# A two-layer decoder trunk with an expert-retrieval FFN: the work beside the expert stream split by engine and re-ordered

## Chip, cores, metric

The kernel runs on one core of one Trainium2 chip. The metric is device microseconds of one execution. The three timed runs of the kernel before took 1700.14, 1714.75 and 1719.7 us (median 1714.75).

## What is computed

The input is 256 tokens of width 1024, in float32. Layer 0 mixes tokens with 8 heads of block attention (at 256 tokens this is plain causal attention) and 8 heads of forgetting attention; layer 1 uses 16 query heads over 2 key/value heads with a window of 128 and sinks. After each mixer comes a PEER FFN: every token picks, for each of 8 heads, 16 of 16384 experts, and applies them as single neurons.

```python
for l in range(DEPTH):                      # DEPTH = 2
    h = rms_norm(x, attn_norm[l])
    x = x + (even_mixer if l % 2 == 0 else odd_mixer)(h, ...)
    h = rms_norm(x, ffn_norm[l])
    x = x + peer_ffn(h, peer_w_query[l], peer_sub_keys[l], peer_down[l], peer_up[l])
# peer_ffn, for each token:
q = (h @ w_query).reshape(8, 2, 64);  s = q . sub_keys        # 8 heads, 2 halves, 128 keys
s1, i1 = top_k(s[:, 0], 16);  s2, i2 = top_k(s[:, 1], 16)
top_s, pos = top_k(s1[:, None] + s2[None, :], 16);  idx = i1 * 128 + i2 at pos
w = softmax(top_s) * gelu(h . expert_down[idx])
out = sum over 8 * 16 experts of w * expert_up[idx]
```

## The kernel before

**Stages.** `STAGES` holds four stages, each one layer for one tile of 128 tokens: 0 is (layer 0, tile 0), 1 is (layer 0, tile 1), 2 and 3 are layer 1. The tokens are the partitions. A stage has a *front* (norm, projections, attention, output projection, query projection, top-k) and an *expert stream* of 128 *slots*, one for each (head, rank). The front of stage 0 is the prelude (`prelude`); the front of stage f = 1, 2, 3 runs beside the expert stream of stage f - 1 (`beside(s)` with f = s + 1); beside the stream of stage 3 there is no front.

**One slot.** For slot n: GpSimd gathers one row of 8 KB per token (down and up vector side by side, 1 MB in all) by an indirect DMA into buffer n % 12 of `rows` (RING = 12; L508). VectorE multiplies the down half with `h_ffn` and sums (`dot`, L1030). ScalarE takes the GELU of four dots at a time (`gelu`, L641), VectorE multiplies by the gates (`weigh`, L1024), ScalarE writes a 128x128 diagonal matrix of the weights (`diag`, L648; DIAGS = 4 buffers), and TensorE multiplies it with the up half into two PSUM banks (`up`, L802, four matmul instructions in the trace for one slot), accumulating over the stage. The gather of slot n + 12 waits for `up_done` of slot n.

**Order.** There is no planner: `SCHEDULE` is one list, written out by hand. Each engine walks it in order and does its own part of every entry; semaphores do the rest. At the entry "slot n" TensorE does `up(n)`, ScalarE `diag(n)` and then `gelu(n + LEAD)`, VectorE `dot(n + LEAD)` and then `weigh` (LEAD = 5). Front entries follow the slot that they are put at. One entry such as `("attn", s, i)` has parts on three engines: TensorE does the scores of head i (L741), the transposes of head i - 1 (L749) and P times V of head i - 2 (L759); VectorE the mask and row maximum of head i (L966); ScalarE the copy of the transposed probabilities of head i - 1 (L516) and then exp of head i (L609).

**Banks.** TensorE's projections use the two banks `mm`, everything short (transposes, scores) the two banks `tp`; uses of a pair alternate in the order of `SCHEDULE` (`bank_uses`).

**Norm.** `sq` sums squares and takes the root on ScalarE, `rs` the reciprocal on VectorE, `rd` (L569) writes a diagonal matrix of it, `tu` (L707) multiplies x with that matrix, so transposing and scaling x in one, and `te` (L903) copies it out with the gains.

**Weights.** The prelude's weights are loaded whole, in 2 MB chunks, six of them into the space of `rows`; the later fronts load halves of 1 MB into two alternating places, each load waiting until the place's last use is done (`loads`, `wait_place`, L488). All are issued on SyncE's queue.

**Top-k.** Each head's top-k is six parts on VectorE, two slots apart, starting at slot 12h - 26 of its stage (`topk_start`); its last part writes `ids` (L879), for which the gathers of that head wait.

Of the kernel before, what the change touches and what calls it, by code (L numbers as in the profile page):

```python
# [54 lines left out]
LEAD = 5  # L55
BATCH = 4
DOTS = 16
DIAGS = 4
# [27 lines left out]
def topk_start(h):  # L86

    return 12 * h - 26


def prelude():

    o = [("sq", 0, 1), ("rs", 0, 1), ("rd", 0, 1), ("tu", 0, 1), ("te", 0, 1)]
    for c in (0, 1):
        o += [("mm", ("proj", 0, c), 0, 8), ("ev", 0, c), ("hs", 0, c), ("hq", 0, c), ("hm", 0, c)]
    o += [("ro", 0), ("mm", ("proj", 0, 2), 0, 8), ("ev", 0, 2), ("mm", ("proj", 0, 7), 0, 8), ("fz", 0), ("fe", 0), ("fl", 0)]
    o += [("mm", ("proj", 0, 3), 0, 8), ("ev", 0, 3)] + [("qk", 0, g) for g in (0, 1, 4, 5)]
    o += [("hs", 0, 3), ("hq", 0, 3), ("hm", 0, 3), ("sq", 1, 1), ("rs", 1, 1), ("rd", 1, 1)]
    for i in range(10):
        o += [("attn", 0, i, 0, 8)]  # L100
        if i < 8:
            o += [("mm", ("proj", 0, 4 + i // 4), 2 * (i % 4), 2 * (i % 4) + 2)]
        if i == 3:
            o += [("ev", 0, 4), ("hs", 0, 4), ("hq", 0, 4), ("hm", 0, 4), ("dc", 0)]
    o += [("ev", 0, 5)] + [("qk", 0, g) for g in (2, 6, 3, 7)] + [("no", 0, 0)]
    for i in range(10):
        o += [("attn", 0, 8 + i, 8, 16)]
        if i == 0:
            o += [("at", 0, 0)]
        if i < 8:  # L110
            o += [("mm", ("proj", 0, 6), i, i + 1)]
        if i == 7:
            o += [("ev", 0, 6), ("ga", 0)]
        if i >= 8:
            o += [("mm", ("out", 0, i - 8), 0, 4)]
    o += [("no", 0, 1), ("ng", 0), ("at", 0, 1), ("mm", ("out", 0, 0), 4, 8), ("xr", 0, 0), ("mm", ("out", 0, 1), 4, 8),
# [3 lines left out]
    o += [("tk", 0, 0, part) for part in range(6)] + [("ge", 0, 0)]  # L120
    o += [("tu", 1, 1), ("te", 1, 1)]
    o += [("tk", 0, 1, part) for part in range(6)] + [("ge", 0, 1), ("gm", 0, 0), ("gm", 0, 1)]
    o += [("lead", m) for m in range(BATCH)]
    for c in (4, 5, 6, 7):
        o += [("mm", ("proj", 1, c), 0, 8)] + ([("ev", 1, c)] if c < 7 else [("fz", 1)])
        if c == 4:
            o += [("hs", 1, c), ("hq", 1, c), ("hm", 1, c)]
    o += [("fe", 1), ("fl", 1)] + [("lead", m) for m in range(BATCH, LEAD)]
    return o


def beside(s):

# [5 lines left out]
    def chunk(use, k, each, after):  # L139
        for n in range(0, KT, each):  # L140
            put(k, ("mm", use, n, n + each))
            k += 1
        for name in after:
            put(k, *name)
            k += 1
        return k

    def heads_of(f, c):
        return [[("ev", f, c)], [("hs", f, c)], [("hq", f, c)], [("hm", f, c)]]

# [21 lines left out]
    put(127, ("sc", f, 2), ("se", f, 2))  # L172
    if f == 1:
        k = chunk(("proj", 1, 0), 1, 1, heads_of(1, 0)) - 4
        k = chunk(("proj", 1, 1), k, 1, heads_of(1, 1) + [[("ro", 1)]]) - 5
        k = chunk(("proj", 1, 3), k, 1, heads_of(1, 3)) - 4
        chunk(("proj", 1, 2), k, 1, [[("ev", 1, 2)]])
        put(22, ("dc", 1), ("ga", 1))
        for n, g in enumerate((0, 4, 1, 5)):
            put(26 + n, ("qk", 1, g))  # L180
        for n, g in enumerate((2, 6, 3, 7)):
            put(30 + n, ("qk", 1, g))
        a = 35
    else:
        put(3, ("sq", f, 1))
        put(4, ("rs", f, 1), ("rd", f, 1))
        put(5, ("tu", f, 1))
        put(6, ("te", f, 1))
        k = chunk(("proj", f, 0), 7, 1, heads_of(f, 0)) - 4
        k = chunk(("proj", f, 1), k, 1, heads_of(f, 1)) - 4  # L190
        k = chunk(("proj", f, 2), k, 2, heads_of(f, 2) + [[("ro", f)]])
        for g in range(5):
            put(k + g, ("qk", f, g))
        a = k + 5
# [12 lines left out]
    put(k + 3, ("tu", f, 2))
    put(k + 4, ("te", f, 2))
    put(k + 5, ("hf", f))
    chunk(("wq", f, 0), k + 4, 1, [[("ev", f, "wq0")], [("pq", f, 0)], [("sc", f, 0), ("se", f, 0)]])  # L210
    chunk(("wq", f, 1), k + 12, 1, [[("ev", f, "wq1")], [("pq", f, 2)], [("pq", f, 3)]])
    put(k + 15, ("pq", f, 1))
    put(k + 16, ("sc", f, 1), ("se", f, 1))
# [15 lines left out]


def bank_uses():

    chunks, short = [], []
    for step in SCHEDULE:
        name = step[0]
        if name == "mm" and step[2] == 0:
            chunks.append(step[1])
        elif name in ("tu", "at"):
            short += [(name, *step[1:], i) for i in range(2 if name == "tu" else 1)]
        elif name in ("dc", "qk", "pq", "sc"):  # L240
            short.append(step)
        elif name == "attn":
            _, s, i, first, end = step
            if i < end:
                short.append(("S", s, i))
            if first <= i - 1 < end:
                short.append(("PT", s, i - 1))
# [3 lines left out]
class Banks:  # L251
# [8 lines left out]

    def freed(self, use):
# [831 lines left out]
```

## Time and profile before

| | |
|---|---|
| median of three runs | 1714.75 us |
| the profiled execution, its own time | 1717.23 us |
| its span, first to last instruction | 1715.3 us |
| granted TensorE clock, mean | 0.937 |
| TensorE matmul busy | 1396.8 us (81%) |
| VectorE busy | 1017.7 us (59%) |
| ScalarE busy | 498.0 us (29%) |
| DMA moved | 609.74 MB, of which 536.90 MB in the gathers |
| first gather issued | 146.86 us |

The profile page is one execution. Busy time is by engine; "PEclk" is the clock granted to TensorE, as a share of 2.4 GHz; the DMA line is the mean busy share of the core's 16 DMA engines in 40 slices of 42.9 us each.

### The profile page before, as it was taken

How to read it: one execution, taken by the hardware profiler on the slowest of the kernel's cores; microseconds unless marked ns; L12 is line 12 of the kernel's file. 1: busy time of each engine (PE TensorE's matmuls, PEld its weight loads, DVE VectorE, ACT ScalarE, POOL GpSimd, SP SyncE). 2: the span in 40 equal slices, each digit the busy share in tenths (PEclk: the TensorE clock that was granted, in tenths of full speed). 3: DMA queues.
4: the chain of work that ended last, by engine and by line, in shares of the span. 5: the costliest groups of instructions: out<-in, count | busy, mean ns of one | idle time of the engine just before them, and what ended most of it. 6: DMA issues, size and time to landing. Idle time of an engine off the chain costs nothing.

```text
span 1715.3 us, 12346 instructions
## 1 busy us (share of the span) xinstructions
PE 1396.8 (81%) x3530; PEld 626.0 (36%) x3530; DVE 1017.7 (59%) x2672; ACT 498.0 (29%) x1190; POOL 569.1 (33%) x516
## 2 busy tenths in 40 slices
PE   7788887788888787777889887777998877787787
PEld 3344433344343333333344343333443332233232
DVE  2125667447445786666545786555744777776543
ACT  2422232433212233443222233334321222222111
POOL 0002232223344442333343443322442544444441
PEclk9799899989999998999999999999999999999998
DMA  9705899868999999988999999977899999999995
GB/s 347 257 1 212 301 413 350 306 231 321 409 413 392 420 417 379 401 299 290 414 414 398 420 418 403 369 254 259 347 413 393 398 420 421 419 420 419 420 420 219
DMA packets 111251, 609.74 MB, mean 355 GB/s; under 512 B 10576, under 2 KB 12880, under 8 KB 45520
## 3 DMA queue, kind: packets, MB, share of 16 engines
q0 software_dynamic: 73728, 536.90, 78.5%
q1 hardware_dynamic: 36736, 71.34, 11.5%
q10 hardware_dynamic: 720, 0.71, 0.1%
q8 instruction: 29, 0.48, 0.1%
q14 instruction: 38, 0.31, 0.0%
HBM read 607.87 MB, written 1.05 MB: 355 GB/s over the span
## 4 chain that ended last, share of the span: by engine, by line
PE 58%; DMA 21%; ACT 10%; issue 6%; DVE 5%; POOL 0%; ACTq 0%; DVEq 0%; POOLq 0%
PE even L802 25%; DMA rows<-experts,ids 19%; PE mm L686 14%; PE odd L802 13%; ACT diags L648 3%; DVE rows L1030 2%; DMA weights<-w_in 2%; PE tp L741 2%; ACT probs L609 1%; PE tp L749 1%; ACT L609 1%; PE tp L707 1%; ACT L633 1%; PE tp L790 1%; ACT probs_t L516 1%
## 5 line engine op out<-in xcount | busy, mean ns | idle before, releaser
L508 POOL DMA_INDIRECT rows<-experts,ids x512 | 568.9, 1111 | 1114.1 <-PE even L802 529.1
L1030 DVE SCALAR_TENSOR_TENSOR rows<-rows,h_ffn 128x1024 f32<-128x1024 f32 x512 | 623.5, 1225 | 246.7 <-DMA rows<-experts,ids 242.9
L802 PE MATMUL even<-rows,diags 128*128 128x512 f32 x1024 | 518.9, 643 | 102.4 <-ACT diags L648 102.0
L802 PE MATMUL odd<-rows,diags 128*128 128x512 f32 x1024 | 499.1, 630 | 118.9 <-ACT diags L648 118.7
L802 PEld LDWEIGHTS odd<-rows,diags 128*128 128x128 f32 x1024 | 194.9, 198 | 391.9 <-issue 206.5
L802 PEld LDWEIGHTS even<-rows,diags 128*128 128x128 f32 x1024 | 199.7, 203 | 356.7 <-issue 219.0
L648 ACT ACTIVATE diags<-cst,w_now 128x128 f32<-128x128 f32 x512 | 184.2, 392 | 226.6 <-DVE w_now L1024 153.1
L686 PE MATMUL mm<-weights,act_t 128*128 128x512 f32 (+1 forms) x208 | 106.5, 602 | 39.8 <-issue 27.6
L641 ACT ACTIVATE gelus<-dots 128x4 f32<-128x4 f32 x128 | 26.1, 204 | 369.9 <-DVE rows L1030 369.5
L686 PE MATMUL mm<-weights,h_ffn 128*128 128x512 f32 x176 | 93.5, 620 | 21.7 <-issue 18.5
L516 ACT COPY probs_t<-tp 128x128 f32<-128x128 f32 (+1 forms) x64 | 20.4, 319 | 192.9 <-PE tp L749 189.8
L641 ACT ACT_TABLE_LOAD x59 | 75.7, 1283 | 1.0
L686 PE MATMUL mm<-rows,act_t 128*128 128x512 f32 x128 | 69.2, 695 | 1.8 <-DVE act_t L903 1.8
L686 PEld LDWEIGHTS mm<-weights,act_t 128*128 128x128 f32 x208 | 39.9, 202 | 83.4 <-issue 68.3
L966 DVE CUSTOM_DVE_ANT_0 probs<-tp,cst,neg_sink 128x128 f32<-128x128 f32 (+1 forms) x32 | 13.4, 417 | 85.2 <-PE tp L741 85.2
L686 PEld LDWEIGHTS mm<-weights,h_ffn 128*128 128x128 f32 x176 | 34.8, 202 | 68.9 <-issue 63.6
L966 DVE CUSTOM_DVE_ANT_0 probs<-tp,cst 128x128 f32<-128x128 f32 (+1 forms) x32 | 11.3, 357 | 76.4 <-PE tp L741 76.4
L1024 DVE TENSOR_TENSOR w_now<-gelus,gates 128x4 f32<-128x4 f32 x128 | 20.3, 159 | 54.0 <-ACT gelus L641 54.0
L910 DVE TENSOR_REDUCE head_ss<-squares 128x8 f32<-128x512 f32 (+1 forms) x14 | 8.8, 629 | 63.1 <-ACT squares L543 63.0
L516 ACT COPY q_t<-tp 64x512 f32<-64x512 f32 (+1 forms) x32 | 18.3, 579 | 92.3 <-PE tp L780 60.4
L1030 DVE DVE_READ_ACCUMULATOR rows<-rows,h_ffn 128x1 f32 x512 | 42.1, 82 | 0.0
L741 PEld LDWEIGHTS tp<-k_t,q_t 64*128 64x128 f32 (+1 forms) x128 | 21.4, 197 | 48.9 <-issue 46.4
(124 smaller groups left out, 951.3 us busy)
## 6 DMA issues: line engine op xcount, KB each, us to landing
weights<-w_in SPq DMA_DIRECT2D x16, 1024.0 KB, 15.9
rows<-w_in SPq DMA_DIRECT2D x6, 2048.0 KB, 16.4
weights<-w_out SPq DMA_DIRECT2D x12, 1024.0 KB, 16.2
weights<-w_query SPq DMA_DIRECT2D x12, 1024.0 KB, 16.6
rows<-experts,ids POOLq DMA_INDIRECT x512, 12.3
rows<-w_out SPq DMA_DIRECT2D x2, 2048.0 KB, 20.8
rows<-w_query SPq DMA_DIRECT2D x2, 2048.0 KB, 21.4
weights<-w_in SPq DMA_DIRECT2D x1, 2048.0 KB, 22.2
```

Source lines behind the costliest of these rows:

```text
L508: pool.indirect_dma_start(out=rows[:, n % RING, :], out_offset=None, in_=experts, in_offset=bass.IndirectOffsetOnAxis(ap=ids[:, n:n + 1], ...
L516: nc.scalar.copy(dst, src).then_inc(banks.freed(use), 1)
L609: nc.scalar.activation(probs[:, i % 2, 0:nkeys], probs[:, i % 2, 0:nkeys], ACT.Exp, scale=-1.0, bias=neg_max[:, i:i + 1], accum_out=row_su ...
L633: nc.scalar.activation(best_v[:, h % 2, :], best_v[:, h % 2, :], ACT.Exp, bias=neg_best[:, h % 2:h % 2 + 1], accum_out=g_sum[:, h % 2:h % ...
L641: nc.scalar.activation(gelus[:, a:a + BATCH], dots[:, a:a + BATCH], ACT.Gelu).then_inc(gelu_done, 1)
L648: nc.scalar.activation(diags[:, n % DIAGS, :], ident, ACT.Copy, scale=w_now[:, n % DOTS:n % DOTS + 1]).then_inc(diag_ready, 1)
L686: ins = nc.tensor.matmul(mm.bank(use)[:, 0:w], tokens[:, k, :], place_at[place_of[load, first]][:, k - first, 0:w], start=(k == 0), stop=( ...
L741: nc.tensor.matmul(tp.bank(use)[:, 0:nkeys], q_t[0:width, i, :], k_t[0:width, kj, 0:nkeys], start=True, stop=True).then_inc(tp_full, 1)
L802: ins = nc.tensor.matmul(pairs[s % 2][c][:, :], diags[:, n % DIAGS, :], rows[:, n % RING, D + CW * c:D + CW * c + CW], start=(j == 0), sto ...
L966: nc.vector.tensor_tensor_reduce(out=probs[:, j % 2, 0:nkeys], in0=tp.bank(use)[:, 0:nkeys], in1=mask, scale=-1.0, scalar=neg_sink[:, j:j ...
L1024: nc.vector.tensor_tensor(w_now[:, a:a + BATCH], gelus[:, a:a + BATCH], gates[:, BATCH * b:BATCH * b + BATCH], ALU.mult).then_inc(w_ready, 1)
L1030: nc.vector.scalar_tensor_tensor(part, part, 1.0, h_ffn[:, m // SLOTS % 2, :], ALU.mult, ALU.mult, accum_out=dots[:, m % DOTS:m % DOTS + 1 ...
```

## The change

What it does, in seven parts:

1. **Attention split.** `attn` becomes six entries: `S`, `mx`, `ex`, `pt`, `pc`, `pv`, each on one engine. For the fronts of stages 1 to 3 they are put at slots b, b + 1, b + 1, b + 3, b + 3 and b + 4. `probs` gets a third buffer, and `S` moves to the `mm` banks there. `qk`, `at`, `pq`, `dc` and `se` are split in the same way, the evacuation a slot behind the transposes.
2. **Diagonals a slot ahead.** At slot n ScalarE does `diag(n + 1)` and, every fourth slot, the GELU of the batch that begins at n + 3; six diagonal buffers in place of four. VectorE weighs the batch n + 2 to n + 5 ahead of its dot of that slot.
3. **LEAD** is 7 in place of 5: VectorE does `dot(n + 7)` at slot n.
4. **Norm scale at evacuation.** `rd` and the diagonal matrix go; `tu` is a plain transpose that waits for x alone, and the copies that evacuate the projections multiply by `rstd` (or by its negative, for the gate's exp).
5. **Semaphores** `mm_full` and `tp_full` become one for each bank.
6. **Prelude re-ordered.** The transposes of tile 1 come earlier, a first part of `("proj", 1, 4)` sits inside the query projection of tile 0, whose first chunk is cut into two of 256 columns (`("wq", 0, 0)` and `("wq", 0, 2)`), `hf` moves into the first top-k, and four of the projections that ran between the first gather and slot 0 are spread around it.
7. **Slots.** Top-k starts at 13h - 26, `cl` at slot 4 in place of 2, the first projection of a front at slot 3 or 8 in place of 1 or 7; the two output projections still take one step of eight a slot.

```diff
-LEAD = 5
+LEAD = 7
-DIAGS = 4
+DIAGS = 6
 def topk_start(h):
-    return 12 * h - 26
+    return 13 * h - 26
 def prelude():
-    o = [("sq", 0, 1), ("rs", 0, 1), ("rd", 0, 1), ("tu", 0, 1), ("te", 0, 1)]
...
-          ("xr", 0, 1), ("sq", 0, 2), ("rs", 0, 2), ("rd", 0, 2), ("tu", 0, 2), ("te", 0, 2), ("hf", 0),
-          ("mm", ("wq", 0, 0), 0, 8), ("ev", 0, "wq0"), ("pq", 0, 0), ("sc", 0, 0), ("se", 0, 0), ("pq", 0, 1), ("sc", 0, 1),
-          ("se", 0, 1), ("mm", ("wq", 0, 1), 0, 8), ("ev", 0, "wq1"), ("pq", 0, 2), ("pq", 0, 3)]
-    o += [("tk", 0, 0, part) for part in range(6)] + [("ge", 0, 0)]
-    o += [("tu", 1, 1), ("te", 1, 1)]
-    o += [("tk", 0, 1, part) for part in range(6)] + [("ge", 0, 1), ("gm", 0, 0), ("gm", 0, 1)]
-    o += [("lead", m) for m in range(BATCH)]
-    for c in (4, 5, 6, 7):
-        o += [("mm", ("proj", 1, c), 0, 8)] + ([("ev", 1, c)] if c < 7 else [("fz", 1)])
...
+    o = [("tu", 0, 1, 0), ("tu", 0, 1, 1), ("sq", 0, 1), ("te", 0, 1, 0), ("te", 0, 1, 1), ("rs", 0, 1)]
...
+    o += [mm(("out", 0, 0), 4, 8), ("xr", 0, 0), mm(("out", 0, 1), 4, 6), ("tu", 0, 2, 0), ("te", 0, 2, 0),
+          mm(("out", 0, 1), 6, 8), ("xr", 0, 1), ("sq", 0, 2), ("rs", 0, 2)]
+    kept = ("proj", 1, 4)
+    o += [mm(kept, 0, 2), mm(("wq", 0, 0), 0, 4), ("tu", 0, 2, 1), ("te", 0, 2, 1), mm(("wq", 0, 0), 4, 8), ("ev", 0, "wq0"),
+          mm(kept, 2, 3), ("pq", 0, 0), ("pe", 0, 0), mm(kept, 3, 5), ("sc", 0, 0), ("se", 0, 0), mm(kept, 5, 8), ("ev", 1, 4)]
+    o += [("tk", 0, 0, part) for part in range(4)] + [("hf", 0)] + [("tk", 0, 0, part) for part in range(4, 6)]
+    o += [mm(("wq", 0, 2)), ("ev", 0, "wq2"), ("pq", 0, 1), ("pe", 0, 1), ("sc", 0, 1), ("se", 0, 1)]
+    o += [mm(("wq", 0, 1)), ("ev", 0, "wq1"), ("ge", 0, 0), ("pq", 0, 2), ("pe", 0, 2), ("pq", 0, 3), ("pe", 0, 3), mm(("proj", 1, 5)), ("ev", 1, 5)]
+    o += [("tk", 0, 1, part) for part in range(3)] + [("gm", 0, 0), ("dot", 0), ("dot", 1)]
+    o += [("tk", 0, 1, part) for part in range(3, 5)] + [("dot", 2), ("tk", 0, 1, 5), ("dot", 3), ("gelu", 0)]
+    o += [mm(("proj", 1, 6)), mm(("proj", 1, 7)), ("weigh", 0), ("dot", 4), ("dot", 5), ("ge", 0, 1), ("diag", 0), ("dot", 6), ("ev", 1, 6)]
 def beside(s):
...
-    for i in range(HEADS + 2):
-        put(a + 3 * i // 2, ("attn", f, i, 0, HEADS))
-    put(a + 16, ("no", f, 0))
+    for i in range(HEADS):
+        b = a + 3 * i // 2
+        for after, name in ((0, "S"), (1, "mx"), (1, "ex"), (3, "pt"), (3, "pc"), (4, "pv")):
+            put(b + after, (name, f, i))
+    for i, k in ((0, a + 16), (1, a + 28)):
+        put(k, ("no", f, i), *([("ng", f)] if f == 1 and i else []))
+        put(k + 1, ("at", f, i))
+        put(k + 1, ("ae", f, i))
...
     def wait_full(self, eng, use):
-        eng.wait_ge(self.full, self.number[use] + 1)
+        n = self.number[use]
+        eng.wait_ge(self.full[n % 2], n // 2 + 1)
...
+            def scaled(dst, src, s, which, func=ACT.Copy, scale=None):
+                act.wait_ge(rstd_ready, norm_no[s, which] + 1)
+                return nc.scalar.activation(dst, src, func, scale=rstd(s, which) if scale is None else scale)
...
                 if step[0] == "slot":
-                    diag(step[1])
-                    if step[1] + LEAD < TOTAL:
-                        gelu(step[1] + LEAD)
+                    n = step[1]
+                    if n + 1 < TOTAL:
+                        diag(n + 1)
+                    if (n + 3) % BATCH == 0 and n + 3 < TOTAL:
+                        gelu((n + 3) // BATCH)
...
                 if name == "tu":
-                    which = rest[0]
-                    pe.wait_ge(rdiag_ready, norm_no[s, which] + 1)
+                    which, i = rest
+                    use = ("tu", s, which, i)
+                    if which == 2:
+                        mm.wait_evacuated(pe, ("out", s, i))
...
+                        ins = nc.tensor.transpose(tp.bank(use)[:, k * P:(k + 1) * P],
+                                                  x[:, t, (4 * i + k) * P:(4 * i + k + 1) * P], ident)
...
                 if step[0] == "slot":
-                    if step[1] + LEAD < TOTAL:
-                        dot(step[1] + LEAD)
+                    n = step[1]
+                    if n >= 2 and (n + 2) % BATCH == 0 and n + 2 < TOTAL:
+                        weigh((n + 2) // BATCH)
+                    if n + LEAD < TOTAL:
+                        dot(n + LEAD)
```

## Rows read from the trace of the kernel before

**Rows 1.** The page: busy time by engine; DMA busy tenths in 40 slices.

```profile
PE 1396.8 (81%) x3530; PEld 626.0 (36%) x3530; DVE 1017.7 (59%) x2672; ACT 498.0 (29%) x1190; POOL 569.1 (33%) x516
...
DMA  9705899868999999988999999977899999999995
```

**Rows 2.** Busy time by stretch: span, engines with instruction counts, PEclk, DMA share, GB/s.

```profile
180.00:210.00 30.00, 25.75 (x52) 11.75 (x53) 23.56 (x64) 8.69 (x19) 7.91 (x7) 0.77 0.73 250
...
313.00:419.00 106.00, 83.65 (x247) 42.48 (x247) 63.58 (x196) 39.93 (x101) 28.40 (x28) 0.89 0.74 267
721.00:811.00 90.00, 65.95 (x189) 30.26 (x190) 58.13 (x182) 38.50 (x101) 26.83 (x26) 0.98 0.85 303
1112.00:1216.00 104.00, 80.45 (x238) 37.34 (x237) 60.20 (x184) 40.80 (x100) 25.87 (x26) 0.92 0.73 257
1400.00:1650.00 250.00, 190.96 (x405) 75.87 (x406) 172.39 (x427) 55.43 (x150) 107.30 (x100) 0.97 1.01 420
48.00:86.00 38.00, 30.10 (x76) 14.07 (x77) 6.42 (x29) 14.93 (x38) 0.00 (x0) 0.73 0.73 238
```

**Rows 3.** Waits, 313 to 419 us: total, times, longest.

```profile
POOL rows L508 <- PE even L802: 77.8, 27, 6.4
ACT probs_t L516 <- PE tp L749: 58.6, 16, 5.9
...
PE even L802 <- ACT diags L648: 23.4, 18, 2.3
```

**Rows 4.** Timeline of one slot's hand-over: start, duration, instruction, idle before.

```profile
372.85 0.37 ACT L516 COPY probs_t<-tp 128x256 f32<-128x256 f32 x1 [4.16 <-PE tp L749]
...
373.25 1.28 ACT L609 ACT_TABLE_LOAD   x1
...
374.54 0.51 ACT L609 ACTIVATE probs<-probs,neg_max 128x256 f32<-128x256 f32 x1
...
375.05 0.38 ACT L648 ACTIVATE diags<-cst,w_now 128x128 f32<-128x128 f32 x1
375.48 2.56 PE L802 MATMUL even<-rows,diags 128*128 128x512 f32 x4 [2.33 <-ACT diags L648]
```

**Rows 5.** Timeline: TensorE's part of one attention head, and what follows it.

```profile
385.62 0.60 PE L741 MATMUL tp<-k_t,q_t 66*128 66x256 f32 x2
...
386.83 0.63 PE L771 MATMUL tp<-cst,attended 128*128 128x128 f32 x4
```

**Rows 6.** Chain that ended last, 1330 to 1362 us: start, duration, what.

```profile
1339.37 19.16 PE even L802 x44
```

**Rows 7.** DMA issues: KB each, us from issue to landing (all gathers; the first weight chunk).

```profile
rows<-experts,ids POOLq DMA_INDIRECT x512, 12.3
...
rows<-w_in SPq DMA_DIRECT2D x1, 2048.0 KB, 12.8
```

**Rows 8.** Timeline of the prelude.

```profile
1.18 9.71 SPq L488 DMA_DIRECT2D rows<-w_in  x3
...
15.14 20.84 PE L686 MATMUL mm<-rows,act_t 128*128 128x512 f32 x48 [0.88 <-DVE act_t L903]
...
70.41 0.45 PE L749 MATMUL tp<-cst,probs 128*128 128x128 f32 x1 [4.44 <-DVE aug L941]
...
115.90 0.69 DVE L999 TENSOR_TENSOR x<-x,mm 128x512 f32<-128x512 f32 x1 [2.75 <-PE mm L686]
...
123.97 1.28 DVE L1003 SCALAR_TENSOR_TENSOR h_ffn<-x,rstd,gain_ffn 128x1024 f32<-128x1024 f32 x1
...
133.74 0.63 PE L780 MATMUL tp<-cst,attended 128*64 128x128 f32 x4 [0.75 <-ACT attended L516]
...
136.93 0.29 DVE L830 MAX8 top_v<-scores 128x8 f32<-128x128 f32 x1 [11.68 <-ACT scores L516]
...
146.86 1.07 POOL L508 DMA_INDIRECT rows<-experts,ids  x1 [146.41 <-DVE ids L879]
...
154.03 13.97 PE L686 MATMUL mm<-rows,h_ffn 128*128 128x512 f32 x32 [0.87 <-DVE h_ffn L903]
...
187.24 1.33 POOL L508 DMA_INDIRECT rows<-experts,ids  x1 [16.14 <-PE even L802]
```

More of the change, by code:

```diff
@@ L98, in prelude @@
[L98 to L115, printed above, removed]
@@ L128, in prelude, with mm, heads_of @@
-    o += [("fe", 1), ("fl", 1)] + [("lead", m) for m in range(BATCH, LEAD)]
+    def mm(use, a=0, b=KT):
+        return ("mm", use, a, b)
+    def heads_of(s, c):
+        return [("ev", s, c), ("hs", s, c), ("hq", s, c), ("hm", s, c)]
+    o = [("tu", 0, 1, 0), ("tu", 0, 1, 1), ("sq", 0, 1), ("te", 0, 1, 0), ("te", 0, 1, 1), ("rs", 0, 1)]
+    o += [mm(("proj", 0, 0)), *heads_of(0, 0), mm(("proj", 0, 1)), *heads_of(0, 1), ("ro", 0)]
+    o += [mm(("proj", 0, 2)), ("ev", 0, 2), mm(("proj", 0, 7)), ("fz", 0), ("fe", 0), ("fl", 0), ("sq", 1, 1), ("rs", 1, 1)]
@@ new lines, in prelude @@
+    use = ("proj", 0, 3)
+    o += [mm(use, 0, 4), ("qk", 0, 0), ("qe", 0, 0), ("qk", 0, 4), ("qe", 0, 4), mm(use, 4, 6), ("qk", 0, 1), ("qe", 0, 1),
+          ("qk", 0, 5), ("qe", 0, 5), mm(use, 6, 8), *heads_of(0, 3), ("S", 0, 0), ("mx", 0, 0), ("ex", 0, 0)]
+    companions = [(("proj", 0, c), k) for c in (4, 5) for k in range(KT)]
+    for i in range(1, 8):
+        for use, k in companions[:2]:
+            o += [mm(use, k, k + 1)]
+            if k == KT - 1 and use[2] == 4:
+                o += heads_of(0, 4) + [("dc", 0), ("de", 0)]
+        del companions[:2]
+        o += [("S", 0, i), ("mx", 0, i), ("pt", 0, i - 1), ("ex", 0, i), ("pc", 0, i - 1)]
+        if i >= 2:
+            o += [("pv", 0, i - 2)]
@@ L137, in put, with chunk @@
         at[k].extend(phases)
-    def chunk(use, k, each, after):
+    def chunk(use, k, each):
         for n in range(0, KT, each):
@@ L179, in beside @@
         for n, g in enumerate((0, 4, 1, 5)):
-            put(26 + n, ("qk", 1, g))
+            put(k - 2 + n, ("qk", 1, g))
+            put(k - 1 + n, ("qe", 1, g))
+        k = chunk(("proj", 1, 2), k, 1)
+        put(k, ("ev", 1, 2))
         for n, g in enumerate((2, 6, 3, 7)):
-            put(30 + n, ("qk", 1, g))
-        a = 35
-    else:
[L185 to L194, printed above, removed]
@@ L209, in beside @@
[L209 to L213, printed above, removed]
+            put(fox + n, ("qk", 1, g))
+            put(fox + n + 1, ("qe", 1, g))
+        a = k
+    else:
+        put(6, ("tu", f, 1, 0), ("tu", f, 1, 1), ("sq", f, 1))
+        put(7, ("te", f, 1, 0), ("te", f, 1, 1))
+        put(8, ("rs", f, 1))
+        k = chunk(("proj", f, 0), 8, 1)
+        heads_of(f, 0, k)
+        k = chunk(("proj", f, 1), k, 1)
+        heads_of(f, 1, k)
+        k = chunk(("proj", f, 2), k, 2)
+        k = heads_of(f, 2, k)
+        put(k, ("ro", f))
+        for n, g in enumerate((4, 0, 1, 2, 3)):
+            put(k + 1 + n, ("qk", f, g))
+            put(k + 2 + n, ("qe", f, g))
+        a = k + 4
@@ new lines, in beside @@
+    for i in range(HEADS):
[6 more added lines that the diff above has]
+        put(k + 1, ("ae", f, i))
+    k = a + 30
+    k = chunk(("out", f, 0), k, 1)
+    put(k, ("xr", f, 0))
+    put(k + 1, ("tu", f, 2, 0))
+    put(k + 2, ("te", f, 2, 0))
@@ new lines, in beside @@
+    k = chunk(("out", f, 1), k, 1)
+    put(k, ("xr", f, 1), ("sq", f, 2))
+    put(k + 1, ("tu", f, 2, 1), ("rs", f, 2))
+    put(k + 2, ("te", f, 2, 1))
+    put(k + 3, ("hf", f))
+    k = chunk(("wq", f, 0), k + 2, 1)
+    put(k, ("ev", f, "wq0"))
+    put(k + 1, ("pq", f, 0))
+    put(k + 2, ("pe", f, 0))
+    put(k + 3, ("sc", f, 0), ("pq", f, 1))
+    put(k + 4, ("se", f, 0), ("pe", f, 1))
+    put(k + 5, ("sc", f, 1))
+    put(k + 6, ("se", f, 1))
+    k = chunk(("wq", f, 1), k, 1)
+    put(k, ("ev", f, "wq1"))
@@ L214, in beside @@
+    put(k + 1, ("pq", f, 2))
+    put(k + 2, ("pe", f, 2), ("pq", f, 3))
+    put(k + 3, ("pe", f, 3))
     return at
@@ L237, in bank_uses @@
             chunks.append(step[1])
-        elif name in ("tu", "at"):
-            short += [(name, *step[1:], i) for i in range(2 if name == "tu" else 1)]
-        elif name in ("dc", "qk", "pq", "sc"):
-            short.append(step)
[L242 to L247, printed above, removed]
+        elif name == "S" and step[1]:
+            chunks.append(step)
+        elif name == "pt":
+            short.append(("PT", *step[1:]))
+        elif name in ("tu", "at", "dc", "qk", "pq", "sc", "S"):
+            short.append(step)
     return chunks, short
@@ L259, in bank, with filled @@
         return self.tensors[self.number[use] % 2]
+    def filled(self, use):
+        return self.full[self.number[use] % 2]
     def freed(self, use):
@@ L810, in _ @@
                     up(step[1])
-                elif step[0] not in ("lead", "cl"):
+                elif step[0] in ON_PE:
                     phase(*step)
```

364 lines of the change are left out of this document (187 added, 177 removed).

## The prediction

> **What bounds the kernel now.** I read the page's busy line and DMA line first [rows 1]. TensorE is busy 81% of the span, but the DMA line is at 9 nearly throughout after the first gather, except in three dips and a hole near 100 us. So the expert stream, not an engine, sets most of the time. The table by stretch gives the scale [rows 2]: beside no front (1400 to 1650 us) 100 gathers take 250 us, 2.50 us a slot at 420 GB/s and share 1.01. That is the floor of a slot. In the attention of the three fronts, 28, 26 and 26 gathers take 106, 90 and 104 us, that is 3.79, 3.46 and 4.00 us a slot, at shares of 0.74, 0.85 and 0.73: the DMA engines idle there. The waits say why [rows 3]: GpSimd waits for TensorE's `up` (77.8 us), ScalarE for TensorE's transposes (58.6 us), and TensorE for ScalarE's diagonals (23.4 us). TensorE and ScalarE pass one baton. One hand-over shows it [rows 4]: after the transposes ScalarE copies (0.37), loads a table (1.28), takes exp (0.51) and only then writes the next slot's diagonal (0.38), while TensorE idles 2.33 us. The gather 12 slots on can be issued only after that `up`.
>
> **Attention (split and skewed, diagonals a slot ahead).** The edit adds no arithmetic. It puts `diag(n+1)` in front of slot n's copy and exp, and the copy one slot ahead of its reader, so the 2.6 us of rows 4 lie beside TensorE's next `up`. What is late next? TensorE alone: 44 `up` instructions, 11 slots, in 19.16 us [rows 6], 1.74 a slot; one head from its scores to the end of P times V 1.21 us [rows 5], two heads in three slots, 0.81. Sum 2.55 at full clock, and 2.87 at the 0.89 granted in that stretch. From the other side, TensorE's busy time per slot as it stands is 83.65/28 = 2.99, 65.95/26 = 2.54 and 80.45/26 = 3.09; VectorE's is 63.58/28 = 2.27, 2.24 and 2.32 [rows 2], close behind. The floor is 2.50. I take 2.9 for the fronts of stages 1 and 3 (nearest to 2.87: the clock need not rise) and 2.65 for stage 2, whose heads have 128 keys. Gains: 106 - 28 x 2.9 = 25; 104 - 26 x 2.9 = 29; 90 - 26 x 2.65 = 21; together 75. Bounds: at 2.55 (2.50) it is 35 + 38 + 25 = 98; with half of the excess over TensorE's busy time left, about 35.
>
> ScalarE is not in the sum: it is busy 39.93 us of 106 [rows 2], 1.43 a slot. A table load stands in the trace as 1.28 us with the exp directly behind it [rows 4]. The Trainium skill ("ScalarE: Activation LUTs", What ACT_TABLE_LOAD costs) puts a change of table at about 2.66 us, drain included. By it, at one load in each of two slots, ScalarE would need about 2.1 us a slot, still under 2.9; the row decides, and the sum is the same.
>
> **Prelude up to the first gather.** (a) The first projection starts at 15.14 us behind the norm; its weights were issued at 1.18 and landed 12.8 later [rows 7, 8], at 14.0. Taking the norm off the path gains 1.1, no more. (b) Heads 0 to 7, 48 to 86 us: TensorE is busy 30.10 of 38 at clock 0.73 [rows 2]. The largest stall, 4.44 us [rows 8], stays: the transposes still want the bank that the cumulative sum holds until `hm` is done. I take 2 of the 7.9 idle us; bounds 0 and 14 (all idle gone, clock full). (c) Tile 1's transposes move in front: two groups at 0.63 [rows 8], cost 1.3. (d) From the last residual add (115.90) to the first top-k (136.93) are 21.0 us. New: five steps of 0.87 (13.97/16 [rows 8]) of the kept projection, 4.4; eight half-width steps at half of that, 3.5; three groups of transposes or scores at 0.63, 1.9; three evacuations at 0.69, 2.1; five hand-overs, which I estimate at 0.5 from the 0.75 and 0.87 in the rows, 2.5: 14.4, gain 6.6. `hf` (1.28) now lies inside the first top-k, ahead of `ids`: 5.3 net. Together 1.1 + 2 - 1.3 + 5.3 = 7. Bounds 2 and 19.
>
> **Start of the stream.** The first gather is issued at 146.86, the thirteenth, which needs `up(0)`, at 187.24 [rows 8]: 40.4 us for 12 gathers worth 30 us of DMA, and 180 to 210 us runs at 250 GB/s [rows 2]. In the new order TensorE has behind the first scores some 34 us of work (three kept steps 2.6, half-width chunk 3.5, three whole chunks 21, the rest short pieces), and the first gather comes 11 us into it, so `up(0)` ends about 25 us after the first gather; VectorE's path (second top-k, four dots) needs 17. The DMA then has work all along. Gain: (1 - 250/420) x 30 = 12, less 1 for a stall on the weights of `("proj", 1, 0)`, whose load is issued as late as before relative to its use: 11. Bounds 4 and 14.
>
> **What is added.** VectorE's front pieces now stand behind `dot(k+7)`, not `dot(k+5)`. In a DMA-bound stretch two rows are 5 us; TensorE may wait for such a piece, and the ring covers it. Ten pieces a front (`te`, `hm`, `no`, `xr`, `mx` groups), 30 in all, at 0 to 5 us each, so 0 to 150 us. I take 9, near the lower end, as if two of them were exposed in full: `up(k)` itself needs row k + 4 even now, so TensorE seldom reaches the piece first. Scaling at evacuation, six diagonals, semaphores per bank, top-k at 13h (last ids at slot 75 for a gather issued from slot 100 on): 0, hidden by ScalarE's idle time (66 of 106 us) and, for top-k, by the ring; without that cover some 1 us for each front. The tail is as before: the last batch needs the same dots.
>
> **Sum.** 75 + 7 + 11 - 9 = 84 against the profiled execution's own 1717.2: **1633 us**. Its time is 2.5 above the median of the runs, which is noise here.
>
> **Rivals.**
> 1. *TensorE is a bound of its own.* The granted clock stays where it is (0.89 and 0.92 in two of the stretches [rows 2], a mix of the levels 1.2 and 2.4 GHz), VectorE at 2.3 us a slot leaves little, and a slot stays at 3.4, 3.0 and 3.4: gains 11 + 12 + 16 = 39, with 7 + 5 at the start and 9 added, 42: 1675. For it: TensorE's busy share there is already 0.77 to 0.79. Against: those busy times contain the half-clock stretches that idling brought.
> 2. *The change does not undo the lock-step.* Two `tp` banks shared by transposes of all kinds, and exp waiting for a maximum behind a top-k part and a dot, keep the slot near 3.8. Then only the start gains, 18, less 9: 1708.
> 3. *The wait moves to VectorE (slower).* Ring 12 less LEAD 7 leaves five rows in flight, 12.5 us of DMA at 2.5, against a median landing of 12.3 [rows 7]: exactly at the edge. If TensorE waits the 5 us at most of the 30 hand-overs, 150 us are added and 93 gained: 1774; it decides from 19 exposed ones on (93/5). Against: what was said under the added cost.
> 4. *TensorE is no bound at all.* With the baton gone its work per slot overlaps as the 2.55 at full clock says, the clock rises with the activity, and attention falls to the DMA floor of 2.50: gain 98 in place of 75, 98 + 18 - 9 = 107, time 1610. For it: 11 slots at 1.74 and the stage beside no front [rows 2, 6]. Against: granted 0.89 and VectorE at 2.3. [...]
>
> **Numbers.** Chances: forecast 0.48, spread 1615 to 1660; rival 1 0.25; rival 2 0.07; rival 3 0.09; rival 4 0.11. The range must leave out no more than 2 in 10, so it takes in rivals 1 and 4; with the start terms at their worse ends (16 us) rival 1 reaches 1691, and with them at their better ones (15 us) rival 4 reaches 1595: 1597 to 1695. A change under 1%, 17 us, cannot be told from none: faster takes the forecast, rivals 1 and 4 and a little of rival 2, 0.86; same 0.06; slower 0.08.
>
> **What would show it.** In the new trace: waits of TensorE's `up` for diagonals near 0 in the attention stretches, 2.5 to 2.9 us between gathers, DMA share above 0.85 (rival 2: still 0.75, and ScalarE idle on the transposes before exp). First gather near 140 us, the thirteenth 25 us later. Rival 1: TensorE without idle there but a clock under 0.9. Rival 3: DMA share under 1 in the projection stretches, with TensorE waiting for VectorE's pieces. Wrong it would be if the span outside attention and prelude grew by over 20 us.

## The result

The changed kernel takes 1583.8 us (median of four runs, 1579.0 to 1584.8) against 1712.8 us of the kernel before beside it: ratio 0.926, 95% interval 0.9225 to 0.9294. That is 129 us less. I had forecast 84 us less (1633) in a range of 1597 to 1695: the sign and the place were right, the size was not, and the time lies below the range. In the profiled executions, span 1577.2 us against 1715.3, it is 138 us.

The page of the changed kernel: busy time by engine, granted clock, DMA busy tenths in 40 slices, and the DMA queues (packets, MB, share).

```profile
PE 1342.7 (85%) x3482; PEld 608.3 (39%) x3482; DVE 1023.5 (65%) x2674; ACT 490.3 (31%) x1179; POOL 574.8 (36%) x516
...
PEclk9999989999999999999999999999999989999999
DMA  9905999999999999999999999999999999999995
...
q0 software_dynamic: 73728, 536.90, 83.1%
q1 hardware_dynamic: 36736, 71.34, 12.4%
```

The three dips of the DMA line [rows 1] are gone. From slice 5 to the last but one the DMA engines are busy 90% or more. TensorE's busy time fell by 54 us although it does nearly the same work, while its mean granted clock rose from 0.937 to 0.955: part of what fell is time at the lower clock.

The table by stretch of the changed kernel, with the columns of [rows 2]. The first, third and fourth rows hold the same gathers as the three attention stretches before; the second holds gathers 33 to 47, just ahead of the first; the last has no front beside it.

```profile
281.00:351.00 70.00, 68.64 (x241) 36.48 (x240) 57.95 (x174) 41.96 (x99) 31.59 (x28) 1.00 1.01 418
237.00:281.00 44.00, 42.38 (x123) 19.46 (x121) 36.05 (x93) 18.97 (x39) 17.37 (x15) 1.00 1.01 409
649.00:716.00 67.00, 60.81 (x187) 30.12 (x187) 55.92 (x174) 36.72 (x101) 29.97 (x27) 1.00 1.01 415
1012.00:1080.00 68.00, 67.28 (x234) 34.66 (x234) 58.78 (x175) 39.09 (x99) 28.76 (x26) 1.00 1.00 406
...
1256.00:1509.00 253.00, 195.34 (x409) 76.81 (x408) 179.13 (x457) 55.36 (x150) 107.87 (x100) 0.95 1.01 420
```

In the first row 28 gathers take 70 us where they took 105: 2.5 us a slot, at DMA share 1.01 (0.74 before), 418 GB/s (267) and a granted clock of 1.00 (0.89). TensorE is busy 98% of it. Both limits are met at once.

The waits in that stretch of the changed kernel (total, times, longest), to be laid beside [rows 3]:

```profile
POOL rows L565 <- PE even L862: 39.5, 28, 2.3
ACT probs_t L573 <- PE tp L809: 18.0, 13, 2.5
...
DVE rows L1096 <- DMA rows<-experts,ids: 7.4, 10, 2.0
...
PE even L862 <- ACT diags L703: 1.1, 5, 0.5
```

TensorE's `up` waits for a diagonal in only 1.1 us of the 70 (23.4 of 106 before), ScalarE's wait for transposes is 18.0 us (58.6), and VectorE now waits for rows from the DMA, the sign of the new bound. One stretch of time of the changed kernel shows the order that does it (start, duration, instruction, idle before):

```profile
304.76 0.37 ACT L573 COPY probs_t<-tp 128x256 f32<-128x256 f32 x1 [0.97 <-PE tp L809]
...
305.15 1.28 ACT L661 ACT_TABLE_LOAD   x1
305.23 1.98 PE L862 MATMUL even<-rows,diags 128*128 128x512 f32 x4
...
306.45 0.51 ACT L661 ACTIVATE probs<-probs,neg_max 128x256 f32<-128x256 f32 x1
...
306.95 0.39 ACT L703 ACTIVATE diags<-cst,w_now 128x128 f32<-128x128 f32 x1
...
307.05 0.55 PE L819 MATMUL odd<-v,probs_t 128*128 128x64 f32 x4
...
307.44 1.94 PE L862 MATMUL even<-rows,diags 128*128 128x512 f32 x4
```

These are the copy, table load, exp and diagonal of [rows 4]. But `up` begins at 305.23, with the table load, not after the diagonal; the diagonal of 306.95 is done before the next `up` wants it at 307.44.

Following the issue times of the gathers in both traces, the 136 us between the two last gathers (1682.5 and 1546.25) come from: the first gather, 11.3; gathers 0 to 33, 8.3; 33 to 48, 15.3; the three attention stretches, 105.0 to 69.8, 88.5 to 66.5 and 102.9 to 68.7, together 91; all the rest 10. These are readings of one trace each.

### The profile page after: what moved, and what is told of

Same layout as the page of the kernel before. It is cut to its first block, busy times and chain, and to the rows that moved or that the text cites. A ratio compares the mean times of both kernels' runs of the same rounds, so it can differ in the third digit from the quotient of the medians.

```text
span 1577.2 us, 12300 instructions
## 1 busy us (share of the span) xinstructions
PE 1342.7 (85%) x3482; PEld 608.3 (39%) x3482; DVE 1023.5 (65%) x2674; ACT 490.3 (31%) x1179; POOL 574.8 (36%) x516
## 3 DMA queue, kind: packets, MB, share of 16 engines
q1 hardware_dynamic: 36736, 71.34, 12.4%
## 4 chain that ended last, share of the span: by engine, by line
PE 52%; DMA 35%; DVE 6%; issue 4%; ACT 3%; POOL 0%; SPq 0%; DVEq 0%; ACTq 0%; POOLq 0%
DMA rows<-experts,ids 26%; PE even L862 19%; PE mm L743 15%; PE odd L862 12%; DMA weights<-w_in 5%; DMA weights<-w_query 3%; DVE rows L1096 3%; PE mm L801 1%; PE tp L850 1%; DMA rows<-w_in 1%; ACT diags L703 1%; PE odd L819 1%; PE tp L809 1%; PE tp L790 1%; PE tp L768 0%
## 5 line engine op out<-in xcount | busy, mean ns | idle before, releaser
L862 PE MATMUL even<-rows,diags 128*128 128x512 f32 x1024 | 498.1, 618 | 33.2 <-ACT diags L703 32.9
L862 PEld LDWEIGHTS even<-rows,diags 128*128 128x128 f32 x1024 | 193.4, 196 | 271.6 <-issue 209.8
L743 PE MATMUL mm<-rows,act_t 128*128 128x512 f32 (+1 forms) x144 | 65.6, 605 | 6.9 <-DMA rows<-w_in 5.3
L661 ACT ACTIVATE probs<-probs,neg_max 128x128 f32<-128x128 f32 (+1 forms) x64 | 29.1, 454 | 52.8 <-DVE neg_max L1032 52.5
L743 PEld LDWEIGHTS mm<-rows,act_t 128*128 128x128 f32 x144 | 28.6, 207 | 34.0 <-issue 24.7
L1090 DVE TENSOR_TENSOR w_now<-gelus,gates 128x4 f32<-128x4 f32 x128 | 20.9, 163 | 14.1 <-ACT gelus L696 12.4
## 6 DMA issues: line engine op xcount, KB each, us to landing
weights<-w_out SPq DMA_DIRECT2D x12, 1024.0 KB, 17.4
weights<-w_query SPq DMA_DIRECT2D x12, 1024.0 KB, 17.4
```

The costliest lines, as they stand in the source:

```text
L661: nc.scalar.activation(probs[:, i % 3, 0:nkeys], probs[:, i % 3, 0:nkeys], ACT.Exp, scale=-1.0, bias=neg_max[:, i:i + 1], accum_out=row_su ...
L743: ins = nc.tensor.matmul(mm.bank(use)[:, 0:w], tokens[:, k, :], place_at[place_of[load, first]][:, k - first, first_col:end_col], start=(k ...
L862: ins = nc.tensor.matmul(pairs[s % 2][c][:, :], diags[:, n % DIAGS, :], rows[:, n % RING, D + CW * c:D + CW * c + CW], start=(j == 0), sto ...
L1090: nc.vector.tensor_tensor(w_now[:, a:a + BATCH], gelus[:, a:a + BATCH], gates[:, BATCH * b:BATCH * b + BATCH], ALU.mult).then_inc(w_ready, 1)
```

## The experiments

Theory A: the baton, TensorE waiting for a diagonal that ScalarE writes behind copy, table load and exp, was the whole price of attention, and writing the diagonal a slot ahead takes it away. Rival B: the skew of the attention pieces does.

**Without the diagonals ahead.**

```diff
-                    if n + 1 < TOTAL:
-                        diag(n + 1)
+                    diag(n)
...
-                elif step[0] == "diag":
-                    diag(step[1])
```

> The changed kernel, but ScalarE writes diag(n) at slot n, as before, not diag(n+1). All else stays. Theory A (the hand-over of diagonals was the price of the attention stretches): TensorE waits again behind copy, table load and exp, some 1 us in each of 80 slots: 1650 to 1670 us, and the DMA share in the attention stretches falls to about 0.8. Rival B (the skew of the attention pieces carries the gain): under 10 us slower, 1585 to 1595.

Measured: 1643.8 us, ratio 0.963 (0.956 to 0.971), 60 us over the changed kernel and over the next kernel, which ran on the same chip. That is 6 us less than the least that theory A expected. The stretch of the same 28 gathers in this kernel, and its waits:

```profile
283.00:377.00 94.00, 74.79 (x243) 37.66 (x244) 60.01 (x177) 41.63 (x99) 29.62 (x28) 0.96 0.85 318
```

```profile
POOL rows L565 <- PE even L859: 66.1, 28, 5.9
ACT probs_t L573 <- PE tp L806: 44.0, 16, 5.4
...
PE even L859 <- ACT diags L703: 19.2, 20, 2.3
```

94 us in place of 70; the 20 waits for diagonals are back, 19.2 us of them, and the clock is below 1.00. Rival B falls.

**Without the skew.** The six pieces of heads i, i - 1 and i - 2 in one slot, beside the stream:

```diff
-    for i in range(HEADS):
+    for i in range(HEADS + 2):
...
-        for after, name in ((0, "S"), (1, "mx"), (1, "ex"), (3, "pt"), (3, "pc"), (4, "pv")):
-            put(b + after, (name, f, i))
+        for behind, name in ((0, "S"), (0, "mx"), (1, "pt"), (1, "pc"), (0, "ex"), (2, "pv")):
+            if 0 <= i - behind < HEADS:
+                put(b, (name, f, i - behind))
```

> The changed kernel, but beside the expert stream the six attention pieces of head i, i-1 and i-2 stand in one slot again, as before; diagonals stay a slot ahead. Theory A: under 10 us slower, 1585 to 1595, since the diagonal is written ahead of the pieces. Rival B: TensorE waits for exp and ScalarE for the transposes within the slot, about 0.9 us in each of 80 slots: 1640 to 1660.

Measured: 1583.6 us (1582.0 to 1586.1), ratio 0.927: nothing lost. Its stretch:

```profile
281.00:350.00 69.00, 67.56 (x238) 35.01 (x236) 59.03 (x174) 42.86 (x100) 29.53 (x29) 1.00 1.01 415
```

**Without either.** Both edits above.

> The changed kernel without either: diagonals at their own slot and the attention pieces unskewed beside the stream. What is left of the change is the prelude, LEAD 7, the norm, the banks and the evacuations a slot behind. Both theories: the attention stretches go back to 3.5 to 4 us a slot, some 110 us, 1680 to 1700 us. If it stays under 1650, a third part (evacuations a slot behind, LEAD, the norm) carries much of the gain.

Measured: 1697.5 us (ten runs, 1691.3 to 1705.0), ratio 0.993 (0.989 to 0.996). The 28 gathers take 106 us, as before:

```profile
291.00:397.00 106.00, 82.52 (x242) 41.08 (x242) 60.47 (x177) 42.84 (x100) 29.89 (x28) 0.89 0.73 263
```

So the prelude, the norm at evacuation, LEAD, the semaphores and the split of the other pieces bring 12 us by themselves (6 to 18 by the interval), and none of it in this stretch. The two attention edits overlap: without the diagonal ahead the skew is worth 54 us (1697.5 to 1643.8), with it nothing; the diagonal ahead is worth 114 us without the skew (1697.5 to 1583.6).

**One edit on the kernel before.**

```diff
-                    diag(step[1])
+                    if step[1] == 0:
+                        diag(0)
+                    if step[1] + 1 < TOTAL:
+                        diag(step[1] + 1)
```

> The kernel before with one edit: diag(n+1) at slot n, four diagonal buffers as before. Theory A: most of the attention gain with that alone, 1714 - 80 = 1630 to 1650 us. Rival B: at most a third of it, 1690 to 1710, since TensorE's transposes of head i-1 still follow exp closely.

Measured: 1597.1 us (1596.4 to 1598.8), ratio 0.935 (0.928 to 0.942): 113 us of gain with four lines, the four diagonal buffers of before and no skew. That is more than the 64 to 84 expected. The same 28 gathers:

```profile
298.00:374.00 76.00, 71.72 (x246) 36.84 (x246) 65.18 (x198) 40.48 (x100) 31.32 (x29) 0.98 1.01 416
```

The DMA is at its floor here too. That 28 gathers take 76 us and not 70 is mostly bytes: 76 us at 416 GB/s are 31.6 MB, 70 us at 418 are 29.3, so more of the weights travel in this stretch. The last gather is issued 119 us earlier than before (1563.1 against 1682.5). The three attention stretches give 80 of these (105.0 to 75.8, 88.5 to 69.7, 102.9 to 71.1); the other 39 lie outside them. Some of that is scatter (the kernel before took 1699.5 to 1719.3 us beside this run), but it suggests that the wait for diagonals cost time there too.

**Half gathers.** The next three take the DMA floor away to see what the engines allow. In the changed kernel:

```diff
-                    out=rows[:, n % RING, :], out_offset=None, in_=experts,
+                    out=rows[:, n % RING, 0:D], out_offset=None, in_=experts,
...
-                                           rows[:, n % RING, D + CW * c:D + CW * c + CW],
+                                           rows[:, n % RING, CW * c:CW * c + CW],
...
```

> The changed kernel with gathers of 4 KB per token in place of 8 KB: only the down rows are gathered, and TensorE multiplies the diagonal with those in place of the up rows, so the result is another one and the DMA engines are no bound. It shows what the engines allow. Theory A (the attention stretches are at the DMA floor, TensorE close under it): a slot of attention at 2.4 to 2.6 us in place of 2.5, total 1430 to 1500 us. Rival C (TensorE or VectorE has much room): attention at 2.1 us or less, total under 1400.

Measured, one execution: 1332.8 us. The 28 gathers:

```profile
267.00:337.00 70.00, 69.13 (x246) 37.18 (x246) 58.57 (x176) 41.98 (x100) 31.96 (x29) 1.00 0.71 214
```

Again 70 us, at half the bytes and share 0.71: TensorE alone, busy 99%, needs 2.5 us for a slot of attention of 256 keys. Beside no front a slot takes 1.91 us (100 gathers in 190.7 us), so attention adds 0.6. In the second stretch, with 128 keys, 26 gathers take 59.9 us, 2.3 a slot, and in the third 66.8, 2.6: TensorE and the DMA floor meet only where heads have 256 keys. The total lies under 1400, where only rival C had put it, since the stretches without attention have more room than I had thought; the attention slot was as theory A expected.

**Half gathers, no skew.**

> The same half gathers, with the attention pieces unskewed. If the skew's gain is only hidden by the DMA floor (theory A), it shows here: attention slots 0.3 to 0.8 us longer than with half gathers and skew, total 25 to 60 us more. Rival D (with the diagonal ahead the skew has nothing left to take away): within 5 us.

Measured, one execution: 1337.8 us. The first stretch takes 69.3 us with the skew and without; the other two are longer by 1.3 and 1.9. Rival D holds, at the edge of its 5 us: next to nothing is left for the skew to take away, with the DMA floor or without.

**The kernel before with half gathers.**

> The kernel before with gathers of 4 KB per token: only down rows, which TensorE also uses in place of the up rows, so the result is another one. It takes the DMA floor away and leaves the hand-over between TensorE and ScalarE. Theory A: the attention slots keep their 3.5 to 4.0 us, since they never were at the floor; total near 1333 us of the changed kernel with half gathers plus at least the gain of the full one, 1460 to 1500. Rival F (the before's attention slots were long because gathers landed late): attention slots fall under 3.0 us, total under 1420.

Measured, one execution: 1504.5 us, 172 over the changed kernel with half gathers. The same 28 gathers and their waits:

```profile
300.00:407.00 107.00, 85.05 (x248) 43.16 (x247) 63.63 (x190) 40.06 (x100) 29.48 (x29) 0.87 0.45 135
```

```profile
POOL rows L508 <- PE even L802: 80.4, 28, 6.6
ACT probs_t L516 <- PE tp L749: 59.8, 16, 7.3
...
PE even L802 <- ACT diags L648: 22.0, 17, 2.3
```

107 us at a DMA share of 0.45, where it was 106 at 0.74: late rows had no part in it, rival F falls.

**The lead.** LEAD 5 ran first on another chip than the changed kernel:

```diff
-LEAD = 7
+LEAD = 5
...
-                    if (n + 3) % BATCH == 0 and n + 3 < TOTAL:
-                        gelu((n + 3) // BATCH)
+                    if (n + 2) % BATCH == 0 and n + 2 < TOTAL:
+                        gelu((n + 2) // BATCH)
...
-                    if n >= 2 and (n + 2) % BATCH == 0 and n + 2 < TOTAL:
-                        weigh((n + 2) // BATCH)
+                    if (n + 1) % BATCH == 0 and n + 1 < TOTAL:
+                        weigh((n + 1) // BATCH)
```

> The changed kernel with LEAD 5: VectorE does dot(n+5) at slot n, GELU and weigh come a slot later each. Theory A: the same within 5 us, 1580 to 1590, the two rows are covered by the ring. Rival E (the dots two slots ahead take part in the gain, ScalarE no longer waits in its GELU): 1600 to 1620. Rival 3 of the prediction, the lead costs something: 1570 to 1578.

Measured: 1576.8 us, ratio 0.925 (0.919 to 0.931), which is where rival 3 had put it. LEAD 6, GELU and weigh where the change has them:

> The changed kernel with LEAD 6, GELU and weigh at their places of the change. If the pieces behind the dots are what the lead costs (rival 3 of the prediction in small), it lies between LEAD 5 (1576.8) and LEAD 7 (1583.8): 1578 to 1582. Rival: the later slot of GELU and weigh was what helped at LEAD 5, then 1583 to 1585.

Measured: 1578.5 us, ratio 0.926. Since these differences are of the size of that between chips, the changed kernel and LEAD 5 ran once more, both on one chip:

> The changed kernel itself, beside the next two on one chip. 1580 to 1586.

> LEAD 5 with GELU and weigh a slot later, as before. If the pieces of VectorE behind two more dots cost what the waits show (9.5, 4.1 and 3.4 us less in the run with LEAD 5), 5 to 8 us under the changed kernel; if the difference was one of chips, within 2 us of it.

Measured: 1578.1 (1576.8 to 1585.5) and 1576.7 us (1575.3 to 1578.3), ratios 0.9248 (0.9218 to 0.9278) and 0.9229 (0.9199 to 0.926): no difference that can be told, though the changed kernel itself is 6 us under its time in the first comparison. The two profiled executions took the same 1578.3 us. Yet the waits of TensorE for VectorE changed as expected. First the changed kernel of this comparison, whole execution, then LEAD 5:

```profile
PE tp L768 <- DVE x L1085: 9.5, 2, 5.2
PE tp L790 <- DVE aug L1018: 4.8, 2, 2.6
PE tp L809 <- DVE aug L1006: 4.5, 1, 4.5
PE tp L831 <- DVE attended L1053: 3.4, 2, 2.5
...
PE tp L831 <- DVE attended L1058: 1.5, 1, 1.5
```

```profile
PE tp L809 <- DVE aug L1006: 4.5, 1, 4.5
...
PE tp L790 <- DVE aug L1018: 0.7, 2, 0.4
```

The 4.5 us of L809 stand in both. The other four are 19.2 us with LEAD 7 and 0.7 with LEAD 5. The longest, 5.2 us, is for the stage's closing add (L1085) behind the dots two rows on: just the mechanism of rival 3. It costs nothing that can be measured: from 545 to 550 us of the changed kernel TensorE is busy 1.45 of 5 us, and the DMA share is 1.01.

**The prelude.** All of the change, but its prelude in the old order (in full chunks, norm first, attention in one step, projections ahead of slot 0). First on another chip:

> The changed kernel with the prelude in its old order (norm, projections, attention in one step, query projection in whole chunks, four projections ahead of slot 0). What is lost is what the order of the prelude brings: by my terms 11 us to the first gather and, with the start of the stream, 18 to 25 us in all: 1602 to 1609. Rival: the start's gain is given back in the DMA-bound stretch behind it, only the 11 remain: 1592 to 1596.

Measured: 1585.3 us, ratio 0.930, below what my terms gave and below the rival. Then beside the changed kernel:

> The old order of the prelude with all else of the change. In the trace its first gather is issued 1.5 us later and its last 5 us later: 3 to 6 us over the changed kernel. If the order of the prelude brought what I had forecast for it and the start of the stream without the norm, 15 or more.

Measured: 1587.0 us (1581.0 to 1589.3) against 1578.1, ratio 0.928 (0.925 to 0.931) against 0.9248 (0.9218 to 0.9278): 9 us by the medians, 5 by the ratios, with intervals that overlap: likely a gain of the order, but not shown beyond doubt, and short of the 15 or more that my forecast asked for. Its first gather is issued at 136.63 us against 136.26, the thirteenth at 175.30 against 163.04, the last at 1556.59 against 1545.60. So the order brings slot 0 earlier, not the first gather. That one came 10 us earlier (146.86 before) with the old order too; what is left for it are the norm at evacuation and the split pieces, which no run takes apart. From the last residual add to the first top-k the old order takes 17.4 us and the new one 11.4, but the new one reaches that add 4.3 us later (113.59 against 109.32) and has `hf` ahead of the gather.

**Beyond the change.** The projection weights are read in pieces of 2 KB. Laid out contiguously for each partition:

```diff
-            return m[a * P:b * P, first:first + w].rearrange("(kt p) n -> p kt n", p=P)
+            return m[:, KT * first + a * w:KT * first + b * w].rearrange("p (kt n) -> p kt n", n=w)
...
```

> The changed kernel with the projection weights laid out so that each partition's part of a chunk is contiguous in memory (16 or 8 KB per partition in place of pieces of 2 KB). The bytes are the same. In the changed kernel the weights take 12.4% of 1577 us for 71.3 MB, 2.74 us a MB, the gathers 2.44. Theory A (all after the first gather is DMA time): the weights of the three fronts, 44 MB, become 0.3 us a MB cheaper, 13 us, and the first projection starts up to 1 us earlier: 1568 to 1574. Rival G (weights land early enough, TensorE sets the projection stretches): 1580 to 1584.

Measured: 1566.6 us (1565.5 to 1571.2), ratio 0.9195 (0.914 to 0.925), 12 us under LEAD 6 on the same chip and just under the 1568 to 1574 of theory A. A 1 MB piece of weights lands 9.1 to 9.6 us after its issue in place of 15.4 to 17.0 (medians from 200 to 500 us of each trace), while a gather lands after 14.9 in place of 11.3. The weights' share of the DMA engines is 11.3% of a shorter span in place of 12.4%: 2.48 us a MB in place of 2.74.

The first attention stretch of this run shows something else. First the 28 gathers, then three pieces of that stretch:

```profile
272.00:350.00 78.00, 74.07 (x240) 38.34 (x238) 60.58 (x179) 43.54 (x102) 30.50 (x28) 0.91 0.99 396
...
272.00:277.00 5.00, 2.77 (x7) 1.04 (x6) 1.58 (x4) 2.34 (x5) 1.95 (x2) 0.96 1.02 421
277.00:282.00 5.00, 4.18 (x8) 1.67 (x7) 3.93 (x12) 2.77 (x7) 0.94 (x1) 0.50 1.01 418
...
292.00:297.00 5.00, 5.00 (x19) 2.58 (x18) 2.95 (x11) 1.54 (x4) 2.22 (x3) 1.00 0.83 274
```

The order of work is that of the changed kernel, and TensorE waits for diagonals in 3.9 us of the 78. But one such wait, 2.2 us, fell into the first piece; in the second the clock was at its lower level (0.50), where the four matmuls of an `up` took 3.8 us in place of 2.0, and the DMA share fell to 0.83 a little later. The stretch takes 78 us at a clock of 0.91, where it took 70 at 1.00.

> Both: LEAD 5 and the contiguous weights. If the two gains are of different kinds they add: 1560 to 1568. If the lead only mattered because weights and gathers met at the DMA engines, no more than the better one of the two.

Measured: 1563.0 us (1562.2 to 1566.4), ratio 0.917 (0.912 to 0.922): the fastest kernel of the study. It is 3.6 us under the contiguous weights alone, with runs that overlap (1562.2 to 1566.4 and 1565.5 to 1571.2), so this does not tell whether the two add. Its first attention stretch has a clock of 1.00 and takes 70 us.

## Why the prediction was wrong

**What bounds the kernel before: right.** DMA floor outside attention, baton inside: shown by the half gathers, which left the 106 us of the stretch at 107, and by the one edit that took them to 76. Outside, the picture was too clean, as the 39 us of that edit suggest.

**The attention term failed, and it carries most of the miss.** I put 2.9, 2.65 and 2.9 us on a slot; measured 2.5, 2.6 and 2.6. The step that failed is "I take 2.9 (nearest to 2.87: the clock need not rise)". I divided TensorE's 2.55 by the clock granted before, 0.89, as if the clock were given. It was 1.00 in all three stretches afterwards; the 2.55 itself was right (70 us for 28 slots, with and without the DMA floor). So the term was 91 where I said 75, close to the 98 of my upper bound. Rival 4, to which I gave 0.11, comes nearest: its clock and its attention slot came true, but not its title, since TensorE is at its own limit there, and its time, 1610, was too long as well. The busy time of 2.99 a slot which I took for a bound "from the other side" was itself inflated by the lower clock; it is 2.45 now (68.64 for 28).

What the clock costs is best seen in the run with contiguous weights: at 0.91 the stretch takes 2.79 us a slot, and 2.55/0.91 is 2.80; 5 of the 8 us that it is longer are TensorE's busy time (74.07 against 68.64). So the division was sound, the clock put into it was not. That the clock rose because the idling went is argued, not shown. In this stretch the kernels with the waits for diagonals have 0.87 to 0.96, those without have 0.98 to 1.00 but for that one with 0.91. In the other two stretches kernels with the waits also reach 0.98 (the kernel before, second stretch) and 1.00 (without the diagonals ahead, third stretch, 16 us of such waits). No run varies the clock alone.

**The weight-load share.** The Trainium skill ("Perfetto Trace Analysis", Identifying the Most-Contended Engine) calls the matmul busy share a poor measure of how close TensorE is to its roofline, and judges its headroom by MFU, the share of peak arithmetic reached, and by the weight-load share. In the first attention stretch the weight-load share was 0.40 against 0.79 for matmuls (42.48 and 83.65 of 106 us), which spoke for room, and the stretch did become shorter. At 0.52 in the changed kernel (36.48 of 70 us) it would still speak for room, and the half gathers show that there is none: with a matmul busy share of 0.99 at full clock the stretch stayed at 70 us. Here the measurement sides with the matmul share, read at full clock.

**The stretch that I left out.** I read the attention stretches as 28, 26 and 26 slots. The idle time began earlier, with the transposes of q and k: gathers 33 to 48 took 59.8 us and now take 44.5, 15 us that stood in no term. The row before:

```profile
256.00:316.00 60.00, 46.03 (x126) 20.17 (x125) 34.35 (x92) 18.55 (x37) 15.24 (x15) 0.97 0.93 352
```

Not all of it was idle time: 60 us at 352 GB/s are 21.1 MB and 44 us at 409 are 18.0 MB for the same 15 gathers, so about half of the 15 us are bytes of weights that now travel in other stretches. A last 10 us are spread over the rest. With a table of all the stretches I would have seen the gap: the criterion is a DMA share under 1, not the name of the phase.

**The added 9 us: nearly zero.** I charged VectorE's pieces behind two more dots. The waits exist (19 us of TensorE's time in all, four kinds), and removing them gains 1.4 us, inside the noise. The cover that I named myself, the ring, is enough for all of them.

**Prelude and start: 18 forecast, 20 found, in part by luck.** First gather 11.3 earlier (7 forecast), gathers 0 to 33 8.3 shorter (11 forecast). In parts: (a) 1.6 where I said 1.1, since the first weights landed at 13.6; (b) the 4.5 us wait for the cumulative sum's bank stayed, as said; (d) the piece from the last add to the first top-k was mis-sized, 11.4 us where I built 14.4 and it was 21.0 before. The first gather follows 11.3 us behind the first top-k, as computed, and the thirteenth 26.8 us behind the first (25 said, 40.4 before). But with the old order of the prelude the first gather comes at 136.63 us too. So the 5.3 us that I put on the order in (d) are not what brought it forward: what the order saves there it gives back before the last add, and the gain came with the norm and the split pieces, on which I had put little.

**Sum.** Found 91 + 15 + 10 + 20 = 136 where I summed 75 + 0 + 0 + 18 - 9 = 84. 16 of the 52 us are the attention slots, mostly the clock put into the first and the third; 25 are the stretches without a term, 9 the charge for the lead, 2 the prelude. The range was too high at its lower end because I laid it by the attention windows alone. Two of its sums do not come out either: the start terms at their worse ends are 12 us below what I took (2 + 4 against 7 + 11), and 6 below rival 1's own, not 16, so rival 1 reaches 1681 and not 1691; and with all idle gone at full clock heads 0 to 7 would have gained 16 us (38 less 30.10 x 0.73), not 14. Neither touches the miss.

## What to carry to other kernels

When two in-order engines pass work to and fro in a loop, look for the one small instruction that the other engine waits for, and move it ahead of the long ones: that edit alone gave 113 us here, where the whole change gave 129, and with it in place a full skew of the attention pieces gave nothing more. Do not carry a clock over from a stretch with idling into one without; cost the busy engine at full clock as well, and let the range reach there. And charge a wait only where no buffer covers it: 19 us of new waits cost nothing that could be measured while rows were in flight.

## What the chip showed that I had not expected

The clock granted to TensorE in attention went from 0.89 to 1.00 with a change that gives it no more work. I estimate that as worth 0.3 us a slot (2.55/0.89 less 2.55); the one such stretch with all else of the change at a clock of 0.91 took 8 us longer than at 1.00. With heads of 256 keys TensorE's limit and the DMA floor then coincide at 2.5 us. And how weights lie in memory matters at equal bytes: 1 MB in pieces of 8 KB per partition in place of 2 KB landed in 9 us in place of 16 among the gathers, and the layout gave 12 us.
